# Whole products behind half hand-overs in the closing part, cross attention by pairs of heads, and four gate products a slot earlier

## The chip, the cores and the metric

The kernel runs as one program on the 8 cores of one Trainium2 chip. Every core computes the first transformer block in full (256 tokens, width 1024) and of the second block only its own 32 tokens where that is possible; nothing is exchanged between cores. The metric is the device time in microseconds (us) of the slowest core. Engines are called PE (TensorE, matmuls), DVE (VectorE), ACT (ScalarE), POOL (GpSimd) and SP (which only issues DMAs here).

## The reference, cut to what matters

All arithmetic is float32. What the change touches:

```python
def memory_cross_attention(xn, memn, wq, wk, wv, wo):      # first block: 4 heads of 128
    q, k, v = heads(xn @ wq), heads(memn @ wk), heads(memn @ wv)
    p = softmax(q @ k.T * 128 ** -0.5)
    return (p @ v).reshape(b, s, 512) @ wo

def hybrid_mixer(h, ...):                                   # second block
    proj = h @ w_in                                         # queries, keys, values, two merge gates
    y_fox, y_nsa = fox_attention(...), nsa_attention(...)   # three NSA branches: cmp, slc, win
    g = sigmoid(merge_logit)                                # [tokens, 2, 1024]
    return (g[0] * (y_fox @ w_branch[0]) + g[1] * (y_nsa @ w_branch[1])) @ w_out

def peer_ffn(h, wq, subkeys, u, v):                         # 16384 one-neuron experts
    q = (h @ wq).reshape(T, 8, 2, 128)
    s = einsum(q, subkeys)                                  # two lists of 128 scores for each head
    s1, s2 = top16(s[..., 0, :]), top16(s[..., 1, :])
    top_s, pos = top16(all 256 sums s1 + s2)                # picks 16 experts a head and token
    return sum_k softmax(top_s)[k] * gelu(h . u[idx_k]) * v[idx_k]
```

Around each part stands a residual addition and an RMS norm.

## The kernel before, in words

**Weights.** `wstream` is a list of pieces of 128 x 1024 float32 (512 KB), read in one fixed order by SP's DMA queue. Pieces of the first block go through four raw buffers; ACT rounds each into a high half (`round_piece`, L1526) and DVE subtracts to get the low half (`remainder`, L2047), and a product with three terms (`mm3`, L694, L697, L698) uses both. `feed(key)` and `take(key, k)` write these two steps into the instruction order of ACT and DVE. The last 60 pieces, those for the own 32 tokens, are used unsplit (`own_chunk`, L896): SP loads each into a place that an earlier piece has left (`landings` works the places out; the semaphore `own_used` counts pieces that PE has used up). `second_layer` is the order in which split (`s`) and unsplit (`u`) pieces are used, and must agree with PE's order.

**Order of work.** Each engine's instruction order is written out by hand. PE's results go through four PSUM banks (`ring`) in the order of `jobs()`: the job n waits until the job n-4 has been taken out. `acc` is four more banks for sums over many pieces.

**Cross attention (some 192 to 225 us).** `proj_unscaled(("cq", 0), 2)` gives the queries of heads 0 and 1 for all tokens, `proj_T(("cq", 1), ...)` those of heads 2 and 3. A unit is a tile of 128 tokens and a pair of heads; the four units come in the order tile 0 with heads 0,1, tile 0 with heads 2,3, tile 1 with heads 0,1, tile 1 with heads 2,3. A unit is `score` on PE (L973), scaling and maximum on DVE (`scaled_scores`, L2084 and L2091), two Exp on ACT (`exponents`, L1570), `turn` (four transposes, L993), a copy on ACT (`turned_weights`, L1583), `pv` (L1022) and `weighted` on DVE (L2107). The outputs of a tile are transposed (`tile_to_T`, L952), copied and rounded by ACT (`turned_tile`) and the rest taken by DVE (`rest_tile`, L2035). Then `proj_acc(2, ...)` multiplies them with the four pieces of w_co: tile 0 over all four chunks, then tile 1, in products of 128 x 512. `joint` on DVE and `joint_roots` on ACT apply the norm and the residual to each tile; between their steps stand the two rounding steps of the next pieces. `tile_T` transposes the new x, `tile_XH` (ACT, L1515) and `tile_XL` (DVE, L2003) split it, and `proj_unscaled(("up", 0), 3)` (L746 to L756) is the first product of the feed-forward part.

**Gate products.** `merges(first, last)` are the 16 own-row products of the merge gates, one piece each: 0 to 2 inside ("kk",), 2 to 4 behind it, then `compress(0, 4)` around ("fv", 0), 4 to 6 inside ("fv", 1), 6 to 8 behind it, 8 to 10 inside ("vv",), and the rest between the last attention steps, the last three behind `pv(WIN)`.

**The closing part (from 501 us).** `branch(0)`, transposing of the NSA output (`attended_T(1, on)`), `branch(1)`; DVE multiplies by the gates (L2561); PE adds and transposes both sides at once (job "mT", L1369), DVE copies 128 x 256 (L2562); eight `wout` pieces; DVE adds the residual (L2565); PE transposes (L1236), DVE applies the gain (L2461); `query(0)`, the eight pieces of the first half of the PEER queries, and one piece of `query(1)`; ACT copies 128 x 256 (L1874), PE transposes, ACT copies (L1876), PE multiplies with the keys (L1411), DVE finds the best 16 of two lists (`sixteen`, L2585 to L2595), of their sums, and the expert numbers (`routes`, L2632). POOL then gathers experts (L1940): 32 gathers, each of 8 KB for 128 rows, into seven slots, after it has waited until `query(1)` is through (`through(pool, ("pq", 7), 1)`). Six slots lie where weight pieces lay. For each gather DVE forms dot products (L2653), ACT the coefficients (L1891), PE the sum (L1455).

Of the kernel before, what the change touches and what calls it, by code (L numbers as in the profile page):

```python
# [6 lines left out]
P = 128  # L7
# [5 lines left out]
NR = 4  # L13
# [69 lines left out]
def slots():  # L83
# [39 lines left out]
def second_layer():  # L123
# [10 lines left out]
    for k in (FV, FV + 2):  # L134
        order += some(2) + [("s", k), ("s", k + 1)] + some(2)
# [95 lines left out]
def jobs():  # L231
# [8 lines left out]
    def attention(units, u0):  # L240
        for i in range(len(units) + 2):
# [10 lines left out]
            if units is ATT2 and i == 4:  # L252
                job(("coT", 0), "coT_ready")
# [47 lines left out]
    job(("cq", 1), "cq_copied")  # L301
    attention(ATT2, len(ATT1))
    job(("coT", 1), "coT_ready")
# [39 lines left out]
    job(("mT",), "mT_ready")  # L343
    job(("xT2",), "u_ready")
    job(("ssum",), "rms_u")
    for h in range(2):
        job(("pqT", h), "pq_turned")
        job(("ps", h), "ps_copied")
        if h == 0:
            job(("xeR", 0), "xe_split")  # L350
            job(("xeR", 1), "xe_split")
# [9 lines left out]
def build(nc, a):  # L361

    with ExitStack() as ctx:
# [22 lines left out]
        experts = [sb(f"experts{r}", at + r * 2 * DM, 2 * DM) for r in range(NUV - 1)]  # L386
# [162 lines left out]
        experts.append(area[:, further_at:further_at + 2 * DM])  # L549
# [122 lines left out]
        def _(pe):  # L672
# [130 lines left out]
            def proj_T(name, key, X=X2, between=None):  # L803

                b = bank(name).rearrange("p (k t) -> p k t", k=2)
                for k in range(2):
# [3 lines left out]
                    for c in range(KC):  # L810
                        ins = mm3(b[:, k, :], part(r, lambda z: z[:, c * P:(c + 1) * P]), (X[0][:, c, :], X[1][:, c, :]),
                                  c == 0, c == KC - 1, q if c == 0 else 0)
                done(ins, name)
# [21 lines left out]
            def proj_acc(use, keys, src, need=None, hooks={}):  # L835
# [15 lines left out]
                groups = [[c] for c in range(single)] + [list(range(c, c + 4)) for c in range(single, last, 4)]  # L851
# [39 lines left out]

            def own_chunk(out, key, X, c, last, release=False):

                w = own_piece(key, c)
                for n in range(NQ):
                    ins = mm(out[n * TO:(n + 1) * TO, 0:QC], X[:, c // 2, c % 2, :], w[:, n * QC:(n + 1) * QC],  # L896
# [42 lines left out]
            def rows_to_T(name, src, c0, n=2):  # L939
# [6 lines left out]
                done(ins, name)  # L946

            def tile_to_T(name, src, t):

                b = bank(name)  # L950
                for c in range(4):
                    ins = nc.tensor.transpose(b[:, c * P:(c + 1) * P], src[:, t, c * P:(c + 1) * P], ident)  # L952
# [73 lines left out]
            def attention(units, u0):  # L1026
                steps = len(units) + (2 if units is ATT1 else 1 if units is ATT2 else 0)
                for i in range(steps):
                    if i < len(units) and not (units is ATT2 and i == 0):
# [17 lines left out]
                    if units is ATT2 and i == 4:  # L1047
                        pe.wait_ge(S("att_out"), len(ATT1) + 2)
                        tile_to_T(("coT", 0), oc, 0)
# [136 lines left out]
            def first_scores():  # L1186

                pe.wait_ge(S("first_copied2"), 2)
                score(len(ATT1))

            proj_T(("cq", 1), ("cq", 1), X2, first_scores)
            pe.wait_ge(S("cq_copied"), 1)
            attention(ATT2, len(ATT1))

            def cross_out_T():

                pe.wait_ge(S("att_out"), len(ATT1) + len(ATT2))
                tile_to_T(("coT", 1), oc, 1)

            def crossed(t, c):  # L1200

                if c == 0:
# [1680 lines left out]
```

## Time and profile before

| what | value |
|---|---|
| three runs | 646.07, 647.58, 647.61 us; median 647.58 us |
| the profiled execution | 644.2 us; span of its slowest core 642.4 us, so 1.8 us lie around the span |
| spans of the 8 cores | 637.4 to 642.4 us |
| busy share of the span | PE 89%, PE weight load 73%, DVE 66%, ACT 50%, POOL 6% |
| the chain that ended last, by engine | PE 64%, DVE 15%, DMA 13%, issue 4%, ACT 3% |
| HBM | 144.4 MB read, 227 GB/s over the span |

The profile is of one execution on its slowest core, core 3. Times are us from the start of the span. Busy PE time counts a matmul until its modelled end, so that short waits look shorter than they are. "The chain" follows the work that ended last back from the end: each step to what released it. "PEclk" is the granted clock of PE, 1.00 for 2.4 GHz and 0.50 for 1.2 GHz.

### The profile page before, as it was taken

The numbers are of one execution on the slowest core, as the hardware profiler recorded it, in microseconds if no ns is written. First come the engines' busy times: TensorE is split into PE (matmuls) and PEld (weight loads), VectorE is DVE, ScalarE is ACT, GpSimd is POOL, SyncE is SP. The second block draws the span as 40 slices with busy tenths as digits, with TensorE's granted clock in tenths as the row PEclk, the third lists the DMA queues.
The fourth block names the chain that finished last, engine by engine and source line by source line (L and its number), as shares of the span: only waits on it lengthen the run. The fifth ranks groups of instructions, "written<-read, shape, count | busy, mean of one in ns | idle before, by whom it ended". The sixth has DMA issues, their size and how long they took to land.

```text
span 642.4 us, 10995 instructions; the slowest of 8 cores (637.4 to 642.4 us)
## 1 busy us (share of the span) xinstructions
PE 571.5 (89%) x4270; PEld 470.4 (73%) x4270; DVE 425.4 (66%) x797; ACT 321.2 (50%) x582; POOL 38.9 (6%) x53
## 2 busy tenths in 40 slices
PE   2999999999997999999999999999999871977774
PEld 2989998998886789999999888888787530222221
DVE  3888678896586488988888754486743259533343
ACT  4877441685486577556655643386333511211112
POOL 1000000000000000000000000000000004332220
PEclk9999999999999999999999999999999995555555
DMA  8956658234534166977766678539859967999994
GB/s 230 299 170 197 201 194 227 67 123 140 195 103 162 34 191 238 311 275 266 267 229 197 193 244 289 192 102 313 275 171 295 330 221 228 340 345 333 345 345 167
DMA packets 36560, 145.27 MB, mean 226 GB/s; under 512 B 4120, under 2 KB 5528, under 8 KB 32284
## 3 DMA queue, kind: packets, MB, share of 16 engines
q1 hardware_dynamic: 29072, 105.40, 49.9%
q0 software_dynamic: 4752, 33.56, 15.3%
q10 hardware_dynamic: 2684, 5.61, 3.1%
q8 instruction: 34, 0.56, 0.3%
q14 instruction: 18, 0.15, 0.1%
HBM read 144.41 MB, written 1.19 MB: 227 GB/s over the span
## 4 chain that ended last, share of the span: by engine, by line
PE 64%; DVE 15%; DMA 13%; issue 4%; ACT 3%; DVEq 0%; ACTq 0%; POOLq 0%
PE ring L694 11%; PE ring L697 10%; PE ring L698 10%; DMA sb_experts<-experts,sb_area 10%; PE acc L694 6%; PE acc L698 6%; PE acc L697 6%; PE acc L896 3%; DMA sb_raw<-wstream 2%; PE ring L1455 1%; DVE sb_halves L2047 1%; PE acc L1435 1%; PE ring L1022 1%; DVE sb_XL L2003 1%; DMA sb_area<-x 1%
## 5 line engine op out<-in xcount | busy, mean ns | idle before, releaser
L1526 ACT ACTIVATE sb_halves<-sb_raw 128x1024 fp32r<-128x1024 f32 x132 | 137.0, 1059 | 105.3 <-PE ring L694 61.1
L2047 DVE TENSOR_TENSOR sb_halves<-sb_raw,sb_halves 128x1024 fp32r<-128x1024 f32 x132 | 157.4, 1223 | 42.8 <-ACT sb_halves L1526 40.9
L694 PE MATMUL ring<-sb_XH,sb_halves 128*128 128x256 f32 x544 | 155.4, 286 | 1.8 <-DVE sb_halves L2047 1.7
L697 PE MATMUL ring<-sb_XL,sb_halves 128*128 128x256 f32 x544 | 153.9, 283 | 0.0
L698 PE MATMUL ring<-sb_XH,sb_halves 128*128 128x256 f32 x544 | 153.8, 283 | 0.0
L694 PEld LDWEIGHTS ring<-sb_XH,sb_halves 128*128 128x128 f32 x544 | 104.3, 192 | 4.8 <-issue 4.6
L697 PEld LDWEIGHTS ring<-sb_XL,sb_halves 128*128 128x128 f32 x544 | 104.3, 192 | 0.0
L698 PEld LDWEIGHTS ring<-sb_XH,sb_halves 128*128 128x128 f32 x544 | 104.3, 192 | 0.0
L1435 PE MATMUL acc<-sb_xrows,sb_row_hot 64*128 64x512 f32 x64 | 38.5, 704 | 34.8 <-DVE sb_area L2653 31.4
L2653 DVE SCALAR_TENSOR_TENSOR sb_area<-sb_experts,acc 128x1024 f32<-128x1024 f32 x28 | 34.1, 1221 | 44.5 <-DMA sb_experts<-experts,sb_area 41.6
L1435 PEld LDWEIGHTS acc<-sb_xrows,sb_row_hot 64*128 64x128 f32 x64 | 16.1, 308 | 61.0 <-DVE sb_area L2653 41.3
L1891 ACT ACTIVATE sb_area<-sb_area 128x1 f32<-128x1 f32 x32 | 6.5, 202 | 71.7 <-DVE sb_area L2653 71.7
L694 PE MATMUL acc<-sb_halves,sb_hidh 128*128 128x512 f32 x88 | 34.9, 396 | 0.0
L697 PE MATMUL acc<-sb_halves,sb_hidh 128*128 128x512 f32 x88 | 34.8, 396 | 0.0
L698 PE MATMUL acc<-sb_halves,sb_hidl 128*128 128x512 f32 x88 | 34.8, 395 | 0.0
L694 PE MATMUL ring<-sb_halves,sb_XH 128*128 128x256 f32 x112 | 32.8, 293 | 0.2 <-DVE sb_area L2519 0.2
L1455 PE MATMUL ring<-sb_experts,sb_area 128*32 128x256 f32 x224 | 30.2, 634 | 3.0 <-ACT sb_area L1892 3.0
L694 PE MATMUL acc<-sb_halves,sb_XH 128*128 128x512 f32 (+1 forms) x80 | 30.9, 387 | 1.2 <-DVE sb_XL L2035 1.2
L697 PE MATMUL ring<-sb_halves,sb_XH 128*128 128x256 f32 x112 | 31.7, 283 | 0.0
L698 PE MATMUL ring<-sb_halves,sb_XL 128*128 128x256 f32 x112 | 31.6, 282 | 0.0
L1940 POOL DMA_INDIRECT sb_experts<-experts,sb_area x27 | 25.4, 942 | 77.4 <-PE ring L1455 48.1
L698 PE MATMUL acc<-sb_halves,sb_XL 128*128 128x512 f32 (+1 forms) x80 | 29.6, 369 | 0.0
(429 smaller groups left out, 971.7 us busy)
## 6 DMA issues: line engine op xcount, KB each, us to landing
sb_raw<-wstream SPq DMA_DIRECT2D x132, 512.0 KB, 5.1
sb_area<-wstream SPq DMA_DIRECT2D x46, 512.0 KB, 6.6
sb_whole<-wstream SPq DMA_DIRECT2D x14, 512.0 KB, 7.8
sb_area<-gains ACTq DMA_DIRECT2D x3, 512.0 KB, 4.9
sb_area<-mem SPq DMA_DIRECT2D x1, 1024.0 KB, 15.1
sb_area<-consts SPq DMA_DIRECT2D x1, 1024.0 KB, 8.3
relvec<-relrow ACTq DMA_DIRECT2D x1, 1024.0 KB
sb_keys<-keys ACTq DMA_DIRECT2D x1, 1024.0 KB, 11.0
```

What stands on the lines that cost most here:

```text
L694: ins = mm(out, w[0], x[0], start=first, stop=False)
L697: mm(out, w[0], x[1], start=False, stop=False)
L698: return mm(out, w[1], x[0], start=False, stop=last)
L896: ins = mm(out[n * TO:(n + 1) * TO, 0:QC], X[:, c // 2, c % 2, :], w[:, n * QC:(n + 1) * QC], start=c == 0, stop=c == last)
L1022: ins = mm(b[:, i * d:(i + 1) * d], attT[0:k, u % 2, (i * nk + j) * P:(i * nk + j + 1) * P], v, start=j == 0, stop=j == nk - 1)
L1435: ins = mm(acc[:, t % 2, h, :], row_hot[0:2 * TO, t % NPAIR, :], xrows[0:2 * TO, h * 512:(h + 1) * 512], start=True, stop=True)
L1455: ins = mm(ring[n * TO:(n + 1) * TO, 0, 0:QC], coef[:, t * TO:(t + 1) * TO], experts[t % NUV][:, at:at + QC], start=t == 0, stop=t == TO - 1)
L1526: A(hi[:, r, :], raw[:, r, :], ACT.Copy).then_inc(S("hi_ready"), 1)
L1891: link(A(gel[:, t:t + 1], act_sum[:, t:t + 1], ACT.Gelu))
L1940: G.indirect_dma_start(experts[t % NUV], None, a["experts"], bass.IndirectOffsetOnAxis(idx[:, t:t + 1], 0)).then_inc(S(f"gathered{t % NUV} ...
L2047: tt(lo[:, r, :], raw[:, r, :], hi[:, r, :].bitcast(F32), ALU.subtract).then_inc(S("lo_ready"), 1)
L2653: stt(out=product[:, t % 2, :], in0=experts[t % NUV][:, 0:DM], scalar=1.0, in1=accf[:, t % 2, :], op0=ALU.mult, op1=ALU.mult, accum_out=ac ...
```

## The change

Three edits; nothing of the arithmetic changes.

1. **Cross attention by pairs of heads.** The units come as heads 0,1 of tile 0, heads 0,1 of tile 1, then heads 2,3 of both. The first two scores and their transposes stand inside the product ("cq", 1), which now writes into `acc`; the transposed outputs are handed on by pairs of heads; the product with w_co takes chunks 0,1 for both tiles, then chunks 2,3. The rounding of the two next pieces stands ahead of the norm (`joint`, `joint_roots` for use 2) instead of inside it.
2. **Gate products.** Four of the sixteen are moved: `merges` 4 to 8 now follow ("kk",) directly, and all later ones move up by two places or four, so that one instead of three stands behind `pv(WIN)`. The stream's order (`slots`, `second_layer`) follows.
3. **The closing part.** `attended_T(1, on)` stands ahead of `branch(0)`. The hand-overs are cut into two sides of 128 columns: gate product, transposes, copies, residual, gain, first query list; the rows of w_out and of the PEER query weights are reordered so that all chunks of side 0 come first. `query(1)` starts only behind the first lists and the expert rows. POOL waits, for each of the first seven gathers, only until the pieces that lay in that slot are used, and the slots are taken in another order.

```diff
-    s += [("merge", i) for i in range(2)]
+    s += [("merge", i) for i in range(4)]
     s += [("cw1", j) for j in range(2)]
-    s += [("merge", i) for i in range(2, 8)]
+    s += [("merge", i) for i in range(4, 8)]
...
+EXPERT_SLOTS = (1, 4, 2, 3, 5, 0)
+NEXT_TO_LAST = 6
+def slot_clear(n):
+    slot = EXPERT_SLOTS[:NUV - 2] + (NEXT_TO_LAST,) + EXPERT_SLOTS[NUV - 2:]
+    return max(q - NSPLIT + 1 for q in range(NSPLIT, NPIECE) if LANDS[q][0] // 2 == slot[n])
...
-        return [(kind, t, [2 * i, 2 * i + 1], 256) for t in range(2) for i in range(2)]
+        return [(kind, t, [2 * i, 2 * i + 1], 256) for i in range(2) for t in range(2)]
...
-                groups = [[c] for c in range(single)] + [list(range(c, c + 4)) for c in range(single, last, 4)]
+                n = 2 if use == 2 else 4
+                groups = [[c] for c in range(single)] + [list(range(c, c + n)) for c in range(single, last, n)]
...  PE, cross attention
-            proj_T(("cq", 1), ("cq", 1), X2, first_scores)
+            proj_T(("cq", 1), ("cq", 1), X2, None,
+                   {(0, 0): lambda: first_heads(c0), (0, 3): lambda: first_heads(c0 + 1), (1, 1): lambda: turn(c0),
+                    (1, 4): lambda: turn(c0 + 1)})
+            pv(c0)
+            pv(c0 + 1)
             pe.wait_ge(S("cq_copied"), 1)
-            attention(ATT2, len(ATT1))
+            score(c0 + 2)
+            score(c0 + 3)
+            pe.wait_ge(S("att_out"), c0 + 2)
+            rows_to_T(("coT", 0), oc, 0)
+            turn(c0 + 2)
...
+            def later_heads():
+                pv(c0 + 2)
+                turn(c0 + 3)
+            def later_heads_T():
+                pe.wait_ge(S("att_out"), c0 + len(ATT2))
+                rows_to_T(("coT", 1), oc, 2)
             proj_acc(2, [("co", i) for i in range(2)], X2, crossed,
-                     {(0, 2): lambda: pv(len(ATT1) + len(ATT2) - 1), (0, 3): cross_out_T, (1, 3): lambda: tile_T(3, 0)})
+                     {(0, 1): later_heads, (1, 0): lambda: pv(c0 + 3), (1, 1): later_heads_T, (1, 3): lambda: tile_T(3, 0)})
...  ACT and DVE, the norm behind it: feed(key) first, no rounding inside, when use == 2
+                if use == 2:
+                    feed(key)
...
-                    if t:
+                    if t and use != 2:
                         remainder(2 * SLOT_AT[key] + 2, (2 * SLOT_AT[key] + 2) % NR)
...
-                remainder(2 * SLOT_AT[key] + 3, (2 * SLOT_AT[key] + 3) % NR)
+                if use != 2:
+                    remainder(2 * SLOT_AT[key] + 3, (2 * SLOT_AT[key] + 3) % NR)
...  PE, gate products
-            merges(2, 4)
+            merges(2, 8)
...  (hidden_rows)
-                merges(4, 6)
...
-            merges(10, 11, True)
+            merges(12, 13, True)
             turn(SLC)
-            merges(11, 12)
+            merges(13, 14)
             turn(WIN)
-            merges(12, 13)
+            merges(14, 15)
             pv(SLC)
             pv(WIN)
-            merges(13, 16)
+            merges(15, 16)
...  PE, closing
+            attended_T(1, on)
             branch(0)
-            attended_T(1, on)
             branch(1)
...
+            for side in range(2):
+                b = bank(("mT", side))
+                for br in range(2):
+                    pe.wait_ge(S("merged"), 2 + side if br else 1)
+                    ins = mm(b[:, 0:P], mg[:, br, side * P:(side + 1) * P], ident, start=br == 0, stop=br == 1)
+                done(ins, ("mT", side))
             pe.wait_ge(S("merge_sigmoid"), 2)
             for c in range(KC):
-                own_chunk(acc[:, 0, 0, :], ("wout", 0), gT, c, KC - 1)
+                if c % NQ == 0:
+                    pe.wait_ge(S("mT_ready"), c // NQ + 1)
+                own_chunk(acc[:, 0, 0, :], ("wout", 0), by_side(gT), c, KC - 1)
...
-            query(1, 0, 1)
-            lists(0)
+            for side in range(2):
+                pe.wait_ge(S("pq_rows"), side + 1)
+                side_T(("pqT", 0, side), pqr[:, 0], side)
+            for side in range(2):
+                pe.wait_ge(S("pq_turned"), side + 1)
+                done(scores(bank(("ps", 0, side))[:, 0:NKEY], side), ("ps", 0, side))
             expert_rows()
-            query(1, 1, KC)
-            lists(1)
+            query(1, 0, KC)
...  POOL
-            through(pool, ("pq", 7), 1)
             for t in range(TO):
                 if t % NPAIR == 0:
                     pool.wait_ge(S("routes"), t // NPAIR + 1)
+                if t < NUV:
+                    pool.wait_ge(S("own_used"), slot_clear(t))
...  DVE, the first lists: eight() for each side as it comes, then next_eight() for both
+                    for side in range(2):
+                        one = slice(side, side + 1)
+                        b = got(dve, ("ps", 0, side))[:, 0:NKEY].unsqueeze(1)
+                        eight(top[:, one], topu[:, one], ps[:, one], 1, b, "ps_copied")
```

## Rows read from the trace of the kernel before

**Rows 1.** Windows by stage, core 3: busy us and instructions by engine, clock, DMA, GB/s.
```profile
191.90:225.50 33.60, 29.07 (x179) 24.61 (x178) 19.99 (x35) 20.21 (x40) 0.00 (x0) 1.00 0.30 95
...
458.80:465.20 6.40, 5.10 (x51) 3.86 (x54) 5.91 (x19) 3.22 (x6) 1.04 (x2) 1.00 0.58 225
...
501.00:520.70 19.70, 16.65 (x258) 9.29 (x258) 3.68 (x13) 6.75 (x18) 0.96 (x1) 1.00 1.00 320
...
530.90:642.40 111.50, 71.25 (x322) 22.96 (x322) 52.86 (x120) 20.81 (x73) 31.05 (x33) 0.50 0.89 303
```

**Rows 2.** Waits of PE, 180 to 240 us: us in total, times, longest.
```profile
PE ring L993 <- ACT sb_area L1570: 2.5, 2, 1.5
PE acc L694 <- DVE sb_XL L2035: 1.2, 2, 1.0
```

**Rows 3.** The chain, 190 to 236 us: start us, us, what.
```profile
194.92 0.86 PE ring L973 x4
...
206.02 0.76 DVE sb_area L2084
...
206.81 0.70 DVE sb_small L2091
...
210.16 0.61 ACT sb_XH L1558
...
229.15 0.88 issue
```

**Rows 4.** Timeline of PE, two neighbouring w_co products: start us, us.
```profile
212.50 0.39 PE L694 MATMUL acc<-sb_halves,sb_XH 128*128 128x512 f32 x1
212.73 0.39 PE L697 MATMUL acc<-sb_halves,sb_XH 128*128 128x512 f32 x1
```

**Rows 5.** Timelines of ACT and DVE: one Exp of a unit, then tile 0's norm.
```profile
207.59 0.51 ACT L1570 ACTIVATE sb_area<-sb_area,sb_small 128x256 f32<-128x256 f32 x1 [1.10 <-DVE sb_small L2091]
...
219.61 0.60 ACT L1485 ACTIVATE sb_area<-acc 128x512 f32<-128x512 f32 x1
...
222.27 1.54 DVE L2070 SCALAR_TENSOR_TENSOR sb_area<-sb_area,sb_small 128x512 f32<-128x512 f32 x2
```

**Rows 6.** Part 5 of the page, the low halves: count | busy, mean ns | idle before.
```profile
L2047 DVE TENSOR_TENSOR sb_halves<-sb_raw,sb_halves 128x1024 fp32r<-128x1024 f32 x132 | 157.4, 1223 | 42.8 <-ACT sb_halves L1526 40.9
```

**Rows 7.** Timeline of PE, 457 to 468 us, the wait behind ("kk",).
```profile
461.11 0.33 PE L1276 MATMUL ring<-sb_fixc,sb_area 128*128 128x128 f32 x1 [0.97 <-DVE sb_area L2517]
```

**Rows 8.** The chain, 498 to 531 us.
```profile
501.03 3.16 PE acc L896 x56
...
504.88 1.93 PE acc L896 x32
...
508.75 3.71 PE acc L896 x64
...
512.54 0.43 DVE sb_area L2565
...
514.11 1.07 PE acc L896 x16
...
518.37 0.48 ACT sb_area L1874
...
520.64 0.51 DVE sb_area L2585 x2
```

**Rows 9.** DVE, 498 to 531 us, groups by form: one of 128 x 128.
```profile
L2128 DVE TENSOR_TENSOR sb_area<-ring,sb_small 128x128 f32<-128x128 f32 x2 | 0.6, 290 | 3.5 <-PE ring L1022 3.5
```

**Rows 10.** Window behind the last weight piece: columns as in rows 1.
```profile
525.00:530.00 5.00, 2.45 (x45) 0.99 (x34) 4.62 (x16) 0.86 (x2) 0.00 (x0) 1.00 0.00 2
```

**Rows 11.** Timeline of POOL, the first gather.
```profile
530.92 1.08 POOL L1940 DMA_INDIRECT sb_experts<-experts,sb_area  x1 [27.95 <-DVE sb_area L2632]
```

**Rows 12.** Timeline of PE, its first product behind the lists.
```profile
531.99 2.04 PE L1435 MATMUL acc<-sb_xrows,sb_row_hot 64*128 64x512 f32 x4 [3.35 <-issue]
```

**Rows 13.** The chain, an own-row product of the same form in the expert stage.
```profile
547.83 1.08 PE ring L1455 x8
```

More of the change, by code:

```diff
@@ L133, in second_layer @@
         order += [("s", k)] + some(2)
-    for k in (FV, FV + 2):
-        order += some(2) + [("s", k), ("s", k + 1)] + some(2)
+    order += some(4)
+    order += some(2) + [("s", FV), ("s", FV + 1)] + some(2)
+    order += [("s", FV + 2), ("s", FV + 3)] + some(2)
     order += some(2) + [("s", VV), ("s", VV + 1)]
@@ L385, in build @@
         at += NFIX
-        experts = [sb(f"experts{r}", at + r * 2 * DM, 2 * DM) for r in range(NUV - 1)]
+        experts = [sb(f"experts{r}", at + r * 2 * DM, 2 * DM) for r in EXPERT_SLOTS]
         whole = sb("whole", at, 3 * NR * PC).rearrange("p (r n) -> p r n", r=3 * NR)
@@ L890, in own_piece, with by_side @@
                 return unsplit(at)
+            def by_side(X):
+                return [X[:, q, side, :] for side in range(2) for q in range(NQ)]
             def own_chunk(out, key, X, c, last, release=False):
                 w = own_piece(key, c)
+                rows = X[c] if isinstance(X, list) else X[:, c // 2, c % 2, :]
                 for n in range(NQ):
-                    ins = mm(out[n * TO:(n + 1) * TO, 0:QC], X[:, c // 2, c % 2, :], w[:, n * QC:(n + 1) * QC],
+                    ins = mm(out[n * TO:(n + 1) * TO, 0:QC], rows, w[:, n * QC:(n + 1) * QC],
                              start=c == 0, stop=c == last)
@@ L1026, in attention @@
             def attention(units, u0):
-                steps = len(units) + (2 if units is ATT1 else 1 if units is ATT2 else 0)
-                for i in range(steps):
-                    if i < len(units) and not (units is ATT2 and i == 0):
+                for i in range(len(units) + 2):
+                    if i < len(units):
                         score(u0 + i)
@@ L1400, in expert_rows, with scores @@
                     done(ins, ("xeR", i))
[L1402 to L1416 removed]
+            def scores(b, j):
+                for g in range(HG):
+                    ins = mm(b[g * TO:(g + 1) * TO], qlist[:, j, g * TO:(g + 1) * TO], keys[:, 4 * g + j, :],
+                             start=True, stop=True)
+                return ins
+            pe.wait_ge(S("merged"), 3)
             query(0, 0, 2)
@@ L1735, in _ @@
             feed(("cq", 1))
-            attention(ATT2, len(ATT1))
+            c0 = len(ATT1)
+            exponents(c0)
+            exponents(c0 + 1)
+            turned_weights(c0)
+            turned_weights(c0 + 1)
+            act.wait_ge(S("first_done"), 3)
+            link(A(cqT[:, 2:4, :], acc[:, 1, 0, :].rearrange("p (k t) -> p k t", k=2), ACT.Copy), "cq_copied")
+            take(("co", 1), 0)
+            turned(("coT", 0), 0)
+            exponents(c0 + 2)
+            turned_weights(c0 + 2)
+            exponents(c0 + 3)
+            turned_weights(c0 + 3)
             take(("co", 1), 1)
-            turned_tile(("coT", 1), 0, 1)
+            turned(("coT", 1), 2)
             root_ready()
@@ L1894, in _ @@
             root_ready()
[L1895 removed]
+            act.wait_ge(S("xo_added"), 3)
             squares(2)
@@ L2152, in attention @@
                         weighted(u0 + i - 2)
-                    if units is ATT2 and i == 4:
-                        take(("co", 1), 1)
             def head_sums(k, src):
@@ L2590, in sixteen, with next_eight @@
                 link(ins, sem)
+            def next_eight(values, places, lists, n):
                 for k in range(n):
@@ L2820, in slot_rows @@
             return two_chunks(f["w_branch_2"][0, i // 2][both], i % 2)
+        by_side = np.concatenate([span(P * (2 * q + side), P) for side in range(2) for q in range(NQ)])
         if kind == "wout":
-            return two_chunks(f["w_out_2"][0], i)
+            return two_chunks(f["w_out_2"][0][by_side], i)
         assert kind == "pq"
         lists = np.concatenate([span(P * (4 * g + 2 * (i // 4)), 2 * P) for g in range(HG)])
-        return two_chunks(f["peer_wq_2"][0][:, lists], i % 4)
+        return two_chunks(f["peer_wq_2"][0][by_side][:, lists], i % 4)
     ws = np.empty((NPIECE, P, PC), np.float32)
```

229 lines of the change are left out of this document (116 added, 113 removed).

## The prediction, made before the changed kernel had run

> **What bounds the kernel now.** I read the windows by stage first, then the waits of PE, then the chain, then timelines around each edit. In [rows 1] the reader sees three different limits. From 191.9 to 225.5 PE is busy 29.07 of 33.60 us, so cross attention has 4.53 us of modelled idle time, and DVE (24.61) and ACT (19.99) are not full: PE waits for single links between them. From 501.0 to 520.7 the DMA share is 1.00, but the chain [rows 8] is made of products and of the hand-overs between them, so what counts there is the length of each hand-over. From 530.9 the share of DMA is 0.89 at 303 GB/s while PE rests a third of the time: the gathers of experts set the end. They begin at 530.92 [rows 11], released by the expert numbers (L2632), not by a place. Five us before that the DMA engines carry nothing, 0.00 [rows 10]. So I take it that the end moves one to one with the first gather, and I add up what each edit does to that moment. Gathers that bunch or spread otherwise would break this.
>
> Durations are of the profiled execution, 644.2 us, 642.4 of it span. It lies 3.4 under the median, 647.58. I take the difference found there from the median.
>
> **Cross attention by pairs of heads.** What goes: the transposes waited for ACT's Exp, 2.5 in two waits, and the w_co products for the low half of the outputs, 1.2 in two [rows 2]; a score waited 0.86 [rows 3]. Together 4.56, which is the idle time of [rows 1].
> What comes: after the second pair of scores, PE has one more score (0.86) and four transposes (about 0.45) before it needs the third unit's weights. In that time DVE scales and takes the maximum, 0.76 + 0.70 [rows 3], which the score and the transposes cover. ACT does the copy of the transposed outputs, 0.61 [rows 3], after these transposes, and then two Exp of 0.51 [rows 5], with links of 0.04 to 0.1: about 2.0 of waiting, a longer one than any of before (1.5 [rows 2]). The second hand-over of outputs waits about 0.3, the first scores about 0.7 for ACT's copies. The new x of tile 0 came 4.2 after the first square (219.61 to 222.27 + 1.54 [rows 5]); it is needed behind 1 chunk of tile 1 and not 3, and 1 chunk is 6 products of 0.23 (212.50 to 212.73 [rows 4]), 1.4; with the last half chunk before it 2.1 are covered, and about 1.8 are waited for. Total 4.8 against the 4.56 that go: the edit moves the waits, and with links left out on both sides I take a loss of 0.1. The bounds are a gain of 4.5 (all idle filled) and a loss of 1.3 (no wait of the new order overlaps with another; I reach that if the second pair's Exp also finds the copy late).
>
> **Rounding ahead of the norm.** DVE's subtraction of 1.22 [rows 6] lies between the two tiles of the norm and again behind the second; the chain shows 0.88 of issue at 229.15 [rows 3], where the low halves of x stand behind it. With it ahead, ACT's high halves are what is late next, and these are already almost there. I take a gain of 1.0; bounds 0 and 1.22.
>
> **Gate products.** A gate piece is 8 products, 3.71 / 8 = 0.46 [rows 8]. Four of them, 1.9, go behind ("kk",), where PE waits 0.97 [rows 7] and 1.30 in all (6.40 - 5.10 [rows 1]). So 1.3 of 1.9 is covered and `compress(0, 2)` and all behind it come 0.6 later; two products leave the path at ("fv", 1) and two behind `pv(WIN)`, 1.9 in all. The stage between 465 and 498 keeps PE nearly full, so covered time counts: `pv(WIN)` ends 0.5 earlier of the 1.3 (the two pieces that fill waits behind ("fv", 1) leave some bare, so I do not take all; bounds 0 and 1.3).
> Between the end of `pv(WIN)` at 501.03 and of `branch(1)` (504.88 + 1.93 = 506.81) are 5.78 [rows 8]: 3 gate pieces and `branch(0)`, 3.16, the transposes, a wait for ACT, 1.93. With 1 gate piece and the transposes first it is: DVE's last output, 0.94 after `pv(WIN)` and now the limit in place of the gate products, transposing and link 0.11, two branches of 1.93: 4.8. Gain 1.0; bounds 0.5 (ACT's copy is waited for in between) and 1.4 (0.46 x 3).
>
> **Hand-overs by side.** One side's operation costs 0.29 [rows 9], or 0.25 for a gain, against 0.43 for both, and the rest of the second side lies beside four products (1.85). By [rows 8]: end of branches to w_out, 506.81 to 508.75, 1.94; it becomes 0.17 + 0.29 + 0.6 for half the transposes + 0.29 and links, 1.46. W_out's end (508.75 + 3.71 = 512.46) to the first query product at 514.11, 1.65, becomes 0.08 + 0.29 + 0.29 + 0.31 and links, 1.06. The query's end (515.49 + 2.77 = 518.26) to the first list at 520.64, 2.38, becomes two half copies of 0.33 on ACT, transposes 0.25 hidden behind the second, a half copy 0.3, one side's keys 0.35 and links, 1.6. Gains 0.48 + 0.59 + 0.78, less 0.1 for DVE's extra steps: 1.75; bounds 0.9 (each extra semaphore link costs 0.1 more) and 2.2.
> The Trainium skill (VectorE: DVE Perf Modes, "The TRN2 errata — SBUF-src ops pay a fixed extra latency per instruction") says that VectorE and ScalarE pay a fixed cost for each instruction and advises large tiles, which speaks against cutting. The trace agrees on the cost, since 128 x 128 takes 0.29 and not half of 0.43; by the rule alone 5 cuts would lose 5 x 0.15 = 0.75.
>
> **The rest.** POOL's wait moved from the second query to places of used pieces gives nothing: the first gather waited for numbers. The 8 pieces of the second query must now land by about 513 at the latest for the first four and 518 for the rest. Places come free up to 7 us earlier because their users moved up, and SP's queue runs at its full 320 GB/s [rows 1], so the stream should end 3 to 4 earlier than its last landing of before (DMA is 0.00 from 525.0). The second query runs while DVE sorts the first lists, and ends before the second lists are due. Price if not: rival 2.
>
> **Sum.** -0.1 + 1.0 + 0.5 + 1.0 + 1.75 = 4.15. Profiled 640.05; median 647.58 - 4.15 = 643.4. With each term at its bounds the least is -1.3 + 0 + 0 + 0.5 + 0.9 = 0.1 and the most 4.5 + 1.2 + 1.3 + 1.4 + 2.2 = 10.6; errors of five terms do not add up that far, so the likeliest case has 641.8 to 645.0. Such runs can tell 0.3%, 1.9 us, from no change: faster is below 645.6, slower above 649.5.
>
> **Rivals.**
> 1. Cross attention's idle time is filled: 2 to 3 more, 641.0. For it: DVE and ACT are under 75% busy there. Against: the new waits above are worked out one by one. Chance 0.08.
> 2. The weight stream bounds the closing part: DMA is at 1.00 there [rows 1], and a product that could start earlier then waits for its piece instead. Then the gains of hand-overs and branches, 2.75, shrink by half: 644.8. Against: places come free earlier. Chance 0.10.
> 3. The new order of cross attention waits for more, since ACT has copies, Exp and rounding in a row: 2.5 lost, 645.9. Chance 0.08.
> 4. Both sides are waited for each time, so that the cuts cost: 0.75 lost and 1.75 not won, 643.4 + 2.5 = 645.9. Against: the first four pieces read only side 0, and they last 1.85. Chance 0.04.
> 5. The granted clock drops for a moment in one of the new gaps of 2. In [rows 12] PE rests 3.35 behind the lists, and from 530.9 its clock is 0.50 [rows 1], 1.2 GHz: the same eight products that took 0.46 take 1.08 [rows 13]. Before that it is 1.00 in every window of [rows 1], with no wait above 1.5 in cross attention. If one lasts 4 us, 4 x 0.46 / 1.08 = 1.7 of work gets done in it: 2.3 lost, in two of them 4.6; 645.7 to 648.0. Chance 0.08.
> 6. The other side: the clock drops in the wait of 2.0 ahead of the third unit's transposes and stays low through the 48 w_co products. These take 48 x 0.23 = 11.0 at 1.00; at 0.50 they take 22.0. 643.4 + 11.0 = 654.4. It makes the kernel slower from the 27th slow product on (6.1 lost). For it: in the expert stage the clock stays at 0.50 although PE is busy 71.25 of 111.50. Against: only transposes and scores stand near the gap, and dense products follow. Chance 0.12. The Trainium skill (TensorE: Matmul & The Clock Gate, "Part 1: The HAM clock gate") calls the throttled state the default, which activity releases; by that the dense products would end it early, and rival 5 would be its form.
>
> **Chances.** Likeliest 0.50, rivals 0.08, 0.10, 0.08, 0.04, 0.08, 0.12. Faster: 0.50 + 0.08 + 0.10 = 0.68. Within 0.3%: 0.08 + 0.04 + 0.08 = 0.20. Slower: 0.12. The range leaves out rival 6, part of rival 5 and the ends of rival 1: 640.5 to 647.2.
>
> **What would show it.** First gather near 526.8 (530.92 - 4.15). In cross attention: a wait of some 2 at the transposes of the third unit, none of 1.5 behind the Exp of the second; a wait of 1.8 at the first transposes of the new x; busy PE near 29 of 33.5. Behind the norm, the low halves start directly after the last sum. No wait of 0.97 where L1276 of before stood. From `pv(WIN)` to the end of the branches 4.8; then 1.46, 1.06 and 1.6. In the closing part no wait of PE for a landing; if there is one of over 0.5, rival 2. A clock below 1.00 before the lists means 5 or 6. Wrong altogether if the first gather comes earlier and the end does not follow: then the gathers are not what sets it.

## The result and the profile after

The changed kernel took 642.68 us (median of 4 runs, 641.62 to 643.32) where the kernel before took 647.04 beside it (4 runs): the ratio is 0.9942, 95% interval 0.9929 to 0.9954, which is 3.8 us less (3.0 to 4.6); the two medians lie 4.4 apart. The forecast was 643.4, 4.15 less than before. The profiled execution took 641.62, the span of its slowest core, now core 6, is 639.8.

Cores start at different moments, so I compare stretches that begin and end on one core, with the median over the eight cores: *cross* runs from DVE's scaling of the query root ahead of cross attention to its first operation of the feed-forward part; *middle* from there to the second product with the gates; *closing* from there to the first gather; *experts* from there to the end. Of the middle I also give its last part, from DVE's first key copy (`foxk`) on.

| stretch | before | after | gain | forecast |
|---|---|---|---|---|
| cross | 50.03 to 50.08 on all cores | 49.82 on six cores, 50.17 on one, 48.56 on core 0 | 0.22, on core 0 1.48 | 0.9 |
| middle (last part) | 264.18 (72.17) | 262.38 (70.36) | 1.8 | 1.5 |
| closing | 23.96 | 22.82 | 1.14 | 1.75 |
| experts | 111.0 | 112.3 | -1.3 | 0 |

The rest of this section shows where these numbers are in the trace. Windows of core 3, columns as in [rows 1]; core 3 reaches cross attention 2.92 earlier in this execution, so the first two are those of [rows 1] moved by 2.92 and 2.90; the third is taken where the stage now lies:

```profile
188.98:222.58 33.60, 28.86 (x180) 25.14 (x179) 21.53 (x36) 20.29 (x41) 0.00 (x0) 0.99 0.39 126
498.10:517.80 19.70, 18.19 (x263) 10.50 (x263) 6.56 (x29) 7.72 (x21) 0.95 (x1) 1.00 1.02 334
524.90:636.00 111.10, 71.19 (x322) 22.98 (x322) 52.89 (x120) 20.86 (x73) 31.05 (x33) 0.50 0.91 304
```

PE is as idle in cross attention as before (33.60 - 28.86 = 4.74 against 4.53), busier around the closing part (18.19 of 19.70 against 16.65; that part begins earlier in this window than in [rows 1], so work behind it is in the sum too), and the expert stage is the same sort of stage. In the first line stands something that is not in [rows 1]: a granted clock of 0.99. Waits of PE in the cross stretch of core 3 (us in total, times, longest), which answer to [rows 2]:

```profile
PE ring L1017 <- ACT sb_area L1615: 1.9, 1, 1.9
PE ring L752 <- DVE sb_area L2122: 1.9, 2, 1.7
PE ring L997 <- DVE sb_halves L2097: 0.7, 1, 0.7
PE acc L713 <- DVE sb_XL L2085: 0.2, 1, 0.2
```

These are the four waits of the forecast: the third unit's transposes 1.9 (forecast 2.0), the new x of tile 0 1.7 (1.8), the first scores 0.7 (0.7), the second hand-over of outputs 0.2 (0.3). One reason differs: the first scores were to wait for ACT's copies, and the trace puts their wait down to DVE's low halves (L2097). What follows the wait for the new x is the clock. The same stretch in windows, first of core 3, where the wait begins after 218, then of core 0, shifted by the 2.6 by which it is later:

```profile
213.00:217.00 4.00, 3.78 (x17) 3.11 (x17) 3.34 (x4) 3.93 (x7) 0.00 (x0) 1.00 0.29 98
217.00:221.00 4.00, 2.12 (x12) 1.36 (x12) 3.79 (x8) 1.18 (x5) 0.00 (x0) 1.00 0.80 249
221.00:225.00 4.00, 4.00 (x21) 3.83 (x21) 2.19 (x6) 2.44 (x9) 0.00 (x0) 0.59 0.11 46
225.00:229.00 4.00, 3.89 (x32) 3.68 (x32) 3.89 (x13) 3.01 (x12) 0.00 (x0) 0.98 0.13 51
```
```profile
215.60:219.60 4.00, 3.78 (x18) 3.12 (x18) 3.33 (x4) 3.93 (x8) 0.00 (x0) 1.00 0.36 113
219.60:223.60 4.00, 2.14 (x12) 1.42 (x11) 3.79 (x8) 1.11 (x5) 0.00 (x0) 1.00 0.58 202
223.60:227.60 4.00, 3.83 (x32) 3.52 (x31) 2.42 (x6) 2.74 (x10) 0.00 (x0) 1.00 0.19 79
```

Both cores are alike up to the wait (PE 2.12 and 2.14 busy). Then core 3 gets a clock of 0.59 on average in the next 4 us, that is 0.50, 1.2 GHz, for most of it, and does 21 instructions where core 0 at 1.00 does 32. Core 0 spends 1.26 less on the cross stretch. Seven of eight cores had such a drop in this execution, none had one ahead of the lists before: rival 5 of the forecast. On six it came behind the wait for the new x, on core 5 already behind the one of 1.9, and there it cost more (50.17 against 48.56):

```profile
205.00:209.00 4.00, 4.00 (x18) 3.49 (x17) 1.75 (x4) 1.69 (x5) 0.00 (x0) 0.57 0.31 70
209.00:213.00 4.00, 4.00 (x26) 3.43 (x25) 0.95 (x3) 1.66 (x2) 0.00 (x0) 1.00 0.17 66
```

What makes the wait for the new x is seen on DVE (core 3, timeline):

```profile
215.06 2.36 DVE L2097 TENSOR_TENSOR sb_halves<-sb_raw,sb_halves 128x1024 fp32r<-128x1024 f32 x2 [0.63 <-ACT sb_halves L1576]
217.33 0.69 DVE L2113 TENSOR_TENSOR sb_area<-acc,sb_area 128x512 f32<-128x512 f32 x1
219.16 1.54 DVE L2122 SCALAR_TENSOR_TENSOR sb_area<-sb_area,sb_small 128x512 f32<-128x512 f32 x2
...
223.28 0.69 DVE L2118 TENSOR_TENSOR sb_area<-acc,sb_area 128x512 f32<-128x512 f32 x1 [1.67 <-ACT sb_area L1531]
```

The first squares on ACT, for which it waits too, end at 215.81 + 0.58 = 216.39:

```profile
215.81 0.58 ACT L1531 ACTIVATE sb_area<-acc 128x512 f32<-128x512 f32 x1
```

So the norm of tile 0 (L2113, 217.33) starts when the two subtractions end, and the rounding that was put ahead of it delays it by 0.9. And tile 1's norm waits 1.67 in its middle for the squares (L1531), which need PE's last three w_co terms, and these stand behind PE's wait. Two runs below test both readings.

In the closing part, PE's first product behind each hand-over (core 3), with DVE's and ACT's rows around it:

```profile
503.44 0.64 PE L927 MATMUL acc<-sb_area 128*32 128x256 f32 x8
...
508.40 0.64 PE L927 MATMUL acc<-sb_area 128*32 128x256 f32 x8 [0.18 <-issue]
...
519.26 0.64 PE L927 MATMUL acc<-sb_area 128*32 128x256 f32 x8 [1.17 <-DMA sb_area<-wstream]
```
```profile
502.12 0.61 DVE L2622 TENSOR_TENSOR sb_area<-sb_area,acc 128x128 f32<-128x128 f32 x2 [1.30 <-PE acc L927]
...
507.23 0.61 DVE L2628 TENSOR_TENSOR sb_area<-sb_area,acc 128x128 f32<-128x128 f32 x2 [3.44 <-PE acc L927]
...
514.42 0.30 DVE L2650 MAX8 sb_area<-ring 128x8 f32<-128x128 f32 x1 [3.49 <-PE ring L1448]
```
```profile
512.66 0.77 ACT L1927 ACTIVATE sb_area<-acc,sb_small 128x128 f32<-128x128 f32 x2 [2.52 <-PE acc L927]
```

From DVE's residual to the first query product are 508.40 - 507.23 = 1.17; before 514.11 - 512.54 = 1.57 [rows 8]. From ACT's copy of the query to the first list 514.42 - 512.66 = 1.76; before 520.64 - 518.37 = 2.27 [rows 8]. The second query waits 1.17 for its pieces. On core 6 this wait is longer (in the second line below the clock is 0.50, so that eight products take 1.08), and one stands in the first query too:

```profile
511.81 0.64 PE L927 MATMUL acc<-sb_area 128*32 128x256 f32 x8 [0.44 <-DMA sb_area<-wstream]
...
523.42 1.08 PE L927 MATMUL acc<-sb_area 128*32 128x256 f32 x8 [3.22 <-DMA sb_area<-wstream]
```

The first gather of core 3, released by the expert numbers as in [rows 11]:

```profile
524.94 1.08 POOL L1997 DMA_INDIRECT sb_experts<-experts,sb_area  x1 [25.89 <-DVE sb_area L2708]
```

It comes 335.01 behind the start of the cross stretch, before 338.07: 3.06 earlier on a core with a drop. On core 0, without one, it comes 4.05 earlier, although its closing stretch took 23.23 and not 22.82.

The two chips of the first eight runs below granted 0.81 for long stretches whatever the kernel, so of these runs the forecasts of time stay untested and only stretches of cores 0 to 3 are read in which the clock was otherwise 1.00, except for up to 4 us at the end of their cross stretches, which 0.81 makes 0.2 to 0.4 longer (`steady` against `steady_again`, the same kernel).

### The profile page after: what moved, and what is told of

It reads as the page before. It is cut to its first block, busy times and chain, and to the rows that moved or that the text cites. A ratio compares the mean times of both kernels' runs of the same rounds, so it can differ in the third digit from the quotient of the medians.

```text
span 639.8 us, 11012 instructions; the slowest of 8 cores (636.0 to 639.8 us)
## 1 busy us (share of the span) xinstructions
PE 573.9 (90%) x4270; PEld 474.5 (74%) x4270; DVE 426.1 (67%) x800; ACT 321.8 (50%) x584; POOL 39.0 (6%) x53
## 4 chain that ended last, share of the span: by engine, by line
PE 46%; DMA 13%; DVE 5%; issue 2%; ACT 1%; SPq 0%; ACTq 0%; DVEq 0%; POOLq 0%
DMA sb_experts<-experts,sb_area 10%; PE ring L713 8%; PE ring L716 7%; PE ring L717 7%; PE acc L713 4%; PE acc L716 4%; PE acc L717 4%; DMA sb_area<-wstream 3%; PE acc L927 2%; PE ring L1501 1%; PE acc L1481 1%; PE ring L1046 1%; PE acc L765 1%; PE acc L775 1%; PE acc L768 1%
## 5 line engine op out<-in xcount | busy, mean ns | idle before, releaser
L2097 DVE TENSOR_TENSOR sb_halves<-sb_raw,sb_halves 128x1024 fp32r<-128x1024 f32 x132 | 157.2, 1223 | 42.0 <-ACT sb_halves L1576 40.2
L713 PE MATMUL ring<-sb_XH,sb_halves 128*128 128x256 f32 x528 | 150.7, 285 | 1.1 <-DVE sb_halves L2097 1.1
L716 PE MATMUL ring<-sb_XL,sb_halves 128*128 128x256 f32 x528 | 149.4, 283 | 0.0
L717 PE MATMUL ring<-sb_XH,sb_halves 128*128 128x256 f32 x528 | 149.3, 283 | 0.0
L713 PEld LDWEIGHTS ring<-sb_XH,sb_halves 128*128 128x128 f32 x528 | 101.2, 192 | 4.0 <-issue 3.6
L716 PEld LDWEIGHTS ring<-sb_XL,sb_halves 128*128 128x128 f32 x528 | 101.3, 192 | 0.0
L717 PEld LDWEIGHTS ring<-sb_XH,sb_halves 128*128 128x128 f32 x528 | 101.3, 192 | 0.0
```

The lines of the kernel that those rows point to most:

```text
L713: ins = mm(out, w[0], x[0], start=first, stop=False)
L716: mm(out, w[0], x[1], start=False, stop=False)
L717: return mm(out, w[1], x[0], start=False, stop=last)
L2097: tt(lo[:, r, :], raw[:, r, :], hi[:, r, :].bitcast(F32), ALU.subtract).then_inc(S("lo_ready"), 1)
```

## The experiments

Rows of a run are of core 0 unless another is named; "the last part of the middle" is the stretch of 72.17 before and 70.36 after.

**The three edits one by one.** Each is the kernel before with the lines of one edit.

> The kernel before with edit 1 alone (cross attention by pairs of heads, rounding ahead of the norm). Stretches are medians over the 8 cores: cross = from DVE's scaling of the query root ahead of cross attention to its first operation of the feed-forward part (before 50.04, after 49.82, but 48.56 on core 0, the only core whose clock did not drop); middle = from there to the second product with the gates (before 264.18, after 262.38); closing = from there to the first gather (before 23.96, after 22.82). Theory (the order saves 1.5, and a dropped clock behind the wait of 1.7 for the new x gives 1.25 back on the cores where it drops): cross 49.8 on cores with a drop and 48.6 on those without, middle and closing as before, time lower by 0.2 to 0.5. Rival (the loss on 7 cores comes from something else in the changed kernel, the gate products or the weight stream): cross 48.6 on all, time lower by 1.5.

Cross was 48.92, 48.74 and 48.61 on cores 0 to 2, which had no 0.50 in it, and 51.96 on core 3, which had two; the last part of the middle was 72.4 on cores 1 to 3 (72.17 before), closing 23.96 on core 0 as before. The theory holds in kind: the edit saves 1.1 to 1.4 and loses more than that on the core where the clock dropped twice. The 0.2 more in the middle is not explained by a row.

> The kernel before with edit 2 alone (four gate products moved forward). Theory (the moved products fill waits behind the key product): middle shorter by 0.9 to 1.3, of the 1.8 that all edits together give there, closing as before, time lower by 0.9 to 1.3. Rival (the gain in the middle comes from the transposes that stand ahead of the first branch): middle shorter by less than 0.4, time the same.

```diff
-            merges(2, 4)
+            merges(2, 8)
...
-            merges(13, 16)
+            merges(15, 16)
```

The last part of the middle took 70.43 on cores 0 to 3 (70.41 to 70.44), 1.74 less than before: more than was expected. PE's wait behind the key product, 0.97 in [rows 7], is gone from its list of waits; the wait for ACT ahead of `branch(1)` stays:

```profile
PE acc L897 <- ACT sb_area L1830: 0.4, 1, 0.4
PE ring L1313 <- ACT sb_area L1824: 0.2, 1, 0.2
PE acc L929 <- DVE sb_area L2529: 0.2, 1, 0.2
```

> The kernel before with edit 3 alone (hand-overs by side, transposes ahead of the first branch, POOL's waits by slot). Theory (hand-overs give 1.1, the transposes 0.5 to 0.9): middle shorter by 0.5 to 0.9, closing 22.8, time lower by 1.6 to 2.0. Rival (the closing part is bound by the weight stream, which now has no later gate products to cover it): PE waits for landings of over 1 us in the first query, closing not under 23.5, time lower by less than 1.

```diff
+            attended_T(1, on)
             branch(0)
-            attended_T(1, on)
             branch(1)
```

The last part of the middle took 71.67 on cores 0 to 3, 0.50 less, and closing 22.80. The stream does not bound it: the second query waits for a landing (1.6 on core 0), but off the path. The gate edit (1.74) and this one (0.50) together give 1.81 and not 2.24. In `gates_alone` PE waits 0.4 for ACT ahead of `branch(1)`; in the changed kernel the transposes take that wait away, but with one gate product left behind `pv(WIN)` they wait for DVE's last output instead (core 0):

```profile
PE ring L1361 <- DVE sb_area L2182: 0.4, 1, 0.4
```

**What the sides give.** The changed kernel with all its cuts, but PE waits for both sides:

```diff
-                    pe.wait_ge(S("mT_ready"), c // NQ + 1)
+                    pe.wait_ge(S("mT_ready"), 2)
```
(the same at the five other waits)

> The changed kernel with the same cut instructions, but PE waits for both sides at each hand-over of the closing part. The closing stretch (second gate product on DVE to the first gather) is 23.96 before and 22.82 in the changed kernel. Theory (the gain is the second side lying beside products of the first): closing 24.5 to 25.0, since 0.3 to 0.45 is lost at each of five hand-overs and each cut costs a fixed part; time 1.7 to 2.2 above the changed kernel. Rival (the gain comes from the query that no longer stands ahead of the lists and from smaller products): closing under 23.5.

Closing took 24.9 on cores 0 to 3, 2.1 more than in the changed kernel and 1.0 more than before. PE's waits there:

```profile
PE ring L1416 <- issue: 1.0, 1, 1.0
PE ring L1416 <- DVE sb_area L2628: 0.8, 1, 0.8
...
PE ring L1448 <- ACT sb_area L1929: 0.6, 1, 0.6
...
PE ring L1406 <- DVE sb_area L2622: 0.4, 1, 0.4
```

So without the overlap the closing edit costs 1.0, all of its parts together, and what makes it a gain is that the consumer starts on the first side, which is worth 2.1.

**The clock.** The changed kernel with products of the unit matrix in PE's waits, whose results nobody uses (both kernels already have 11 of them between the two tiles of the new x); first in the wait for the new x alone, then in the third unit's as well:

```diff
+                    fill = 7 if k == 3 and t == 0 and h == 0 else 11 if t and h == 0 else 0
...
+                if u == len(ATT1) + 2:
+                    for _ in range(7):
+                        mm(b[:, 0:P], ident, ident, start=True, stop=True)
                 pe.wait_ge(S("att_exp"), u + 1)
```

> The changed kernel with 7 products of the unit matrix (1.65 us at full clock) in PE's wait ahead of the first transposes of the new x, so that PE does not stand still there. Theory (the clock drops because of that standstill and costs 1.25): granted clock 1.00 between 200 and 235 on all cores, cross 48.6 on all, time 1.2 below the changed kernel's (near 641.4 where that is 642.7). Rival (the drop is one of the engine's many and is set by other stretches, or costs nothing because DVE is what is late there): the clock drops again or cross stays at 49.8, time as the changed kernel's.

No drop came behind the filled wait on any core, and cores 2 and 3 took 48.78 and 48.94. But cores 0 and 1 dropped earlier, behind the wait of 1.9 that was left, and took 50.62 and 50.37. Windows of core 0, where PE stands still shortly before 207:

```profile
203.00:207.00 4.00, 3.43 (x24) 2.94 (x22) 2.45 (x5) 1.76 (x3) 0.00 (x0) 1.00 0.30 116
207.00:211.00 4.00, 2.67 (x12) 2.27 (x13) 3.43 (x5) 2.85 (x10) 0.00 (x0) 0.83 0.00 0
211.00:215.00 4.00, 4.00 (x23) 3.75 (x22) 0.59 (x2) 1.58 (x2) 0.00 (x0) 0.74 0.36 131
```

The expectation (1.00 on all cores) failed: both waits let the clock drop, sometimes the one, sometimes the other, in `cross_alone` on core 3 both.

> The changed kernel with 7 unit products in each of the two long waits of PE in cross attention (1.90 ahead of the third unit's transposes, 1.73 ahead of the new x), nothing moved. Theory (PE standing still there is what lets the clock drop): no granted clock of 0.50 between 190 and 240 on any core, cross 48.6 to 48.9 on all that are not slowed otherwise. Rival (the drop has another cause): 0.50 again on some cores, with cross of 49.8 or more there.

No 0.50 on any core, cross 48.50 to 48.53 on all eight, 638.74 us, ratio to the kernel before 0.9908 (0.9891 to 0.9925). Nothing was moved, so the price of the standstills is 1.3 on six cores of the first profile and 1.7 on core 5. What is left of the two waits (core 2):

```profile
PE ring L753 <- DVE sb_area L2126: 0.6, 3, 0.2
...
PE ring L1021 <- ACT sb_area L1619: 0.2, 1, 0.2
```

**The wait for the new x.** One rounding step ahead of the norm and one between its tiles:

```diff
-                    feed(key)
+                    round_piece(q, q % NR)
                 acc_square(use, 0, 0)
...
                 for t in range(NT):
+                    if use == 2:
+                        remainder(q + t, (q + t) % NR)
```

> The changed kernel with one of the two rounding steps (ACT and DVE) ahead of the norm and the second between its two tiles. The cross stretch runs from DVE's scaling of the query root ahead of cross attention to its first operation of the feed-forward part: 50.04 before, 49.82 in the changed kernel with a dropped clock, 48.6 to 48.9 without. Theory (DVE's two subtractions, 2.36, delay the norm of tile 0 by 0.9 and so make the wait of 1.7 for the new x): this wait is 0.8 to 0.9, the clock stays at 1.00 behind it, cross 48.6 on all cores, and since the second subtraction then delays tile 1 it is not shorter than that. Rival (the wait is set by ACT's squares or its table load): wait still 1.6 or more, cross as in the changed kernel.

The wait went from 1.7 to 0.8, no clock dropped behind it (cores 4 and 7 dropped behind the other wait), and cross went to 47.83 to 47.97 on cores 0 to 3, at least 0.6 less than without a drop. That it would not be shorter was wrong: the second subtraction, 1.23, falls into the time in which tile 1's norm had waited 1.67, and 0.31 of that wait is left. The rows of core 2:

```profile
PE ring L752 <- DVE sb_area L2126: 1.3, 4, 0.8
```
```profile
225.97 0.69 DVE L2122 TENSOR_TENSOR sb_area<-acc,sb_area 128x512 f32<-128x512 f32 x1 [0.31 <-ACT sb_area L1531]
```

The changed kernel with the transposes of tile 0 behind the last w_co product, so that tile 1's norm does not wait for them, and 8 unit products instead of 11 between the tiles:

```diff
-                     {(0, 1): later_heads, (1, 0): lambda: pv(c0 + 3), (1, 1): later_heads_T, (1, 3): lambda: tile_T(3, 0)})
+                     {(0, 1): later_heads, (1, 0): lambda: pv(c0 + 3), (1, 1): later_heads_T})
+            tile_T(3, 0)
```

> The changed kernel with the transposes of tile 0's new x behind the last w_co product, not ahead of its last three terms, and 8 unit products in place of 11 between the two tiles. Theory (tile 1's norm waits for products that stand behind PE's wait for tile 0): DVE goes from tile 0's norm to tile 1's without a wait; cross 0.4 to 0.5 under the case without a clock drop, 48.2, so 1.6 under the changed kernel. Rival (DVE's 2 remainders and two norms are not what ends the stretch, ACT's high halves are): cross 48.6 or more.

On core 2 DVE goes from one norm to the other without a wait. Cross was 47.54, 47.46 and 47.53 on cores 1 to 3, 1.1 under the case without a drop, so more than the expected 0.4 to 0.5; core 0 dropped behind the third unit's wait and took 49.16.

The same with unit products in both waits:

> The kernel of the run before with unit products in PE's waits: 7 ahead of the third unit's transposes (a wait of 1.90) and 3 ahead of tile 0's. Theory: the clock is 1.00 between 190 and 240 on every core of a die that is not slowed as a whole, cross 48.2 on all of them, time 1.6 to 2 under the changed kernel. Rival (the clock drops whatever PE does in these waits): drops on some cores again and cross of 49.4 there.

47.35 to 47.56 on cores 0 to 3, and 47.7 to 47.9 on the four others; no core had a 0.50 in this stretch. The same kernel on a chip that granted it 1.00 there throughout:

> The kernel of the run steady, beside the changed kernel on one chip. Theory: cross 47.4 to 47.6, so 2.3 under the changed kernel with a dropped clock and 1.2 without; time lower than the changed kernel's by 1.2 to 2.3. Rival (the end is set by the gathers of all cores together, and what one stretch saves is lost there): time within 0.5 of the changed kernel's.

Cross 47.12 to 47.17 on all eight cores, 637.37 us, ratio to the kernel before 0.9891 (0.9875 to 0.9907): 7.1 us less than before (644.43 beside it). The changed kernel had one comparable run on this chip, 640.8; against it the gain is 3.4, more than the expected 1.2 to 2.3. So this version is faster than the kernel before, and by that one run than the changed kernel.

> The changed kernel once more, beside the next three on one chip. Theory (its expert stage, 112.3 from the first gather to the end in its first profile against 111.0 of before, was long by chance): 110 to 111.5 here, as in the eight runs in between; cross stretch 49.8 or more on cores with a dropped clock, 48.6 to 48.9 on the others. Rival (the new order of slots or the earlier gathers make the stage longer): 112 or more again.

Experts took 110.5, as in the eleven other runs (110.2 to 111.2): the 112.3 of the first profile was chance, and the rival falls. Cross was 48.55 to 48.58 on the three cores without a drop and 49.72 to 49.81 on three of the four with one (the fourth, and a core without, had 0.81 inside the stretch).

**POOL's wait.** With the wait of before for the whole second query:

> The changed kernel with POOL's wait of before: the first gather only once the whole second query is through. Theory (the first gather waits for the expert numbers, and the second query ends ahead of them unless its last pieces land late): from the first list to the first gather 10.51 as in the changed kernel, up to 0.7 more on cores where the last piece lands late; time within 0.5 of it. Rival (the second query now stands behind the lists and ends after the numbers): 12 or more from the first list to the first gather on most cores, time 1.5 higher.

10.55 from the first list to the first gather, median of cores, against 10.51; the time was 0.9934 (0.9917 to 0.9951) of the kernel before, against 0.9942 for the changed kernel. Five of its cores had a drop in cross attention. The row of core 0, again released by the expert numbers:

```profile
525.79 1.08 POOL L1996 DMA_INDIRECT sb_experts<-experts,sb_area  x1 [25.93 <-DVE sb_area L2707]
```

The edit of POOL's waits brings next to nothing (0.04), as was forecast.

## Why the prediction came out right, and which of its steps did not

The sum was 4.15; the stretches give 0.22 + 1.8 + 1.14 = 3.2 on a core with a drop, as seven of eight were, and would give 1.48 + 1.8 + 1.14 = 4.4 on one without. The runs give 3.8 (3.0 to 4.6). That 643.4 lies so near to 642.68 is in part luck: two terms were too high and one too low, and a loss to the clock that the sum did not have is half made up by a saving that it did not have either. One row of before was misread: the 0.86 of [rows 3] is the time that four score products take, and the wait ahead of a score was shorter, so that the waits that go add up to 4.4 and not to 4.56:

```profile
PE ring L973 <- ACT sb_area L1562: 0.7, 1, 0.7
```

- **Order of cross attention, -0.1.** The four new waits were sized to within 0.1, one of them by luck (next item). What the sum took as most likely, that they cost nothing but themselves, failed: the clock dropped behind one of them on seven cores. This was rival 5, given 0.08, with a price of 2.3; the price was 1.26, on core 5 1.61. The step that failed is the reading of "no wait above 1.5" at 1.00 as if waits of 1.8 and 2.0 were as safe. Rival 6, a clock that stays low through the w_co products, did not come: on core 5 it fell at the place that rival 6 names, but in the second window shown for it the clock is 1.00 again, and on core 3 it is 0.98 in the last.
- **Rounding ahead of the norm, 1.0.** Half a miss. The low halves of x do lose their wait (on core 3 they start at 225.78, right behind the last sum), and cross without a drop gains 1.48 against the 0.9 of both steps. But the forecast put the whole wait of 1.8 for the new x down to the shorter cover (by its own figures, 4.2 less 2.1, that would be 2.1). Of the 1.7 measured, 0.9 comes from this edit: `split_rounding` took the wait to 0.8. That the size came out is luck. PE's idle time in the cross stretch went from 50.03 - 44.72 = 5.31 (core 3 before) to 48.56 - 44.19 = 4.37 (core 0 after), 0.94; the other 0.5 is less busy time, and I could not assign it.
- **Gate products, 0.5, and the way to the branches, 1.0.** On core 0 PE leaves `pv(WIN)` 65.26 behind the key copy, against 66.16, so 0.9 earlier (bounds 0 to 1.3), and from there to the second gate product are 5.09 against 6.02, so 0.93. The first term was sized too low: of the 1.3 that the moved products fill I let 0.5 come through to the end. The terms of the second add up to 4.91 and not 4.8, a gain of 0.87. Nearly all of it comes from the two gate products that leave this place: in `gates_alone`, without the transposes, this way takes 5.15.
- **Hand-overs, 1.75.** Measured 1.14. From the branches to w_out the gain is 0.45 (forecast 0.48), from w_out to the query 0.40 (0.59), from the query to the first list 0.51 (0.78): the two half copies on ACT take 0.77 together, where the forecast had twice 0.33, an estimate, and behind them stands a second pair. DVE's extra steps cost 0.22 (0.1). Rival 4 was that both sides are waited for; `both_sides` shows what that would have cost, 2.1. The rule of the Trainium skill weighed there (VectorE: DVE Perf Modes, "The TRN2 errata — SBUF-src ops pay a fixed extra latency per instruction"), a fixed cost for each instruction, agrees in direction with this run, in which the closing edit costs 1.0 because nothing lies beside the second side.
- **Weight stream.** The forecast said that PE does not wait for pieces. It does: 1.17 on core 3 and 3.22 on core 6 in the second query, and 0.44 in the first query on core 6. By the forecast's own sign, a wait of over 0.5, this is rival 2. The waits in the second query cost the first gather nothing, since from the first list to it all eight cores took 10.51 or 10.52. From the residual to the first list cores 0 and 6 took 7.60 and 7.69 where the others took 7.19, so rival 2 was there with 0.4 to 0.5 of its 1.4 on two cores.
- **The end follows the first gather one to one.** It holds to within 1 us: experts took 110.2 to 111.2 in all thirteen other profiles, though the stretches ahead differ by up to 5.9. The first profile of the changed kernel was the exception, and by its own time (641.62 against 644.2) the gain would be 2.6.
- **Open.** Both versions with filled waits are about 1 us faster against the kernel before than their stretches add up to (0.9908 is 5.9 us where 1.54 + 1.8 + 1.14 = 4.5; the interval reaches down to 4.8). The experts were 0.5 shorter in both than in the one profile of before, which is within their scatter; the rest no stretch shows.

## What to carry over

Before making one wait longer to be rid of several short ones, ask what the granted clock does after it: here waits of 1.7 and 1.9 cost 1.3 to 1.7 more in slower products on most cores, and seven useless products in each gave that back. Cut a hand-over in two only where the consumer has work on the first half that is longer than the second half takes; without that, the cuts lose. Work put "ahead" of a chain on another engine is free only up to the moment the chain could start.

## Not expected of the hardware

The same kernel on the same chip drops its clock on some cores and not on others behind the same wait: in the first profile of the changed kernel core 0 kept 1.00 through waits of 1.9 and 1.7 and core 3 did not. Seven cores dropped there, four in `changed_again`, five in `pool_whole`, none in `both_waits`, `steady` and `steady_again`. The Trainium skill (TensorE: Matmul & The Clock Gate, "Part 1: The HAM clock gate") says that activity releases the throttle, which agrees with the clock's return to 0.98 under dense products and with 1.00 on all cores once the waits are filled.
